# First loads, the splits and the first products of a hybrid mixer, put in another order

## The edit

The loads come in one row: tile 0 whole, prm, k 0 and 1 of the first chunk of x, tile 1 whole, the other six k in three pieces of two, and the weights of dt last. ScalarE and VectorE take their halves of tile 0, two k of x, tile 1, then six k of x; VectorE scales the weights of dt after these. TensorE does 18 warm-up products where it did 10, the first piece of B0, 6 warm-up products, the first piece of B1, and then each later piece for B0 and B1 side by side; dt_chunk(0) comes after them. Within a piece the order is high by high, low by high, high by low. Everything from dt_chunk(1) on stays.

```diff
--- before.py
+++ after.py
@@ -30,7 +30,7 @@
 NT = NPT + 1
 assert PT * NPT == PREFIX
 DTW = 32
-WARM_UP = 10
+WARM_UP, WARM_BETWEEN = 18, 6
 TOK_TILES = [(PT * m, PT) for m in range(NPT)] + [(PREFIX, OWN)]
 
 
@@ -194,11 +194,12 @@
 
     prm_in, wdt_in, x_own_in, pg_in = map(sem, ("prm_in", "wdt_in", "x_own_in", "pg_in"))
 
-    x_half_in = [sem(f"x_half_in{i}") for i in range(6)]
+
+    x_piece_in = [sem(f"x_piece_in{p}") for p in range(KD // 2)]
+    x_half_in = {(c, h): sem(f"x_half_in{c}{h}") for c in (1, 2) for h in range(2)}
     w_in = [sem(f"w_in{s}") for s in range(SLOTS)]
 
     more_in = [sem(f"more_in{j}") for j in range(len(MORE))]
-    first_in = [sem(f"first_in{t}") for t in range(2)]
     first_hi, first_lo = map(sem, ("first_hi", "first_lo"))
     consts = sem("consts")
     hhi_done, h_ready, h_own_ready, sqa_done, sqb_done, sqb_summed, sq_summed = map(
@@ -269,6 +270,10 @@
             return h_done, HALO_TILES.index(TILES[t]) + 1
         return q_done, UNIT_TILES.index(TILES[t]) + 1
 
+    def x_in_for(c, k):
+
+        return x_half_in[c, k // (KD // 2)] if c else x_piece_in[k // 2]
+
     def short_bank(item):
         return 3 + SI[item] % 2
 
@@ -302,21 +307,19 @@
 
         def load_x(c, h):
             ks = slice(KD // 2 * h, KD // 2 * (h + 1))
-            eng.dma_start(x_in[c][:, ks, :], x_chunks[c][:, ks, :]).then_inc(x_half_in[2 * c + h], 16)
-
-        def load_half(t, h):
-            cols = slice(HALF * h, HALF * (h + 1))
-            eng.dma_start(w_raw[:, t, cols], w_tiles[t, :, cols]).then_inc(w_in[t] if h else first_in[t], 16)
-
-
+            eng.dma_start(x_in[c][:, ks, :], x_chunks[c][:, ks, :]).then_inc(x_half_in[c, h], 16)
+
+        def load_piece(p):
+            ks = slice(2 * p, 2 * p + 2)
+            eng.dma_start(x_in[0][:, ks, :], x_chunks[0][:, ks, :]).then_inc(x_piece_in[p], 16)
+
+        load_w(0)
         eng.dma_start(prm[:], params).then_inc(prm_in, 16)
+        load_piece(0)
+        load_w(1)
+        for p in range(1, KD // 2):
+            load_piece(p)
         eng.dma_start(wdt_raw[:], w_dt).then_inc(wdt_in, 16)
-        load_half(0, 0)
-        load_x(0, 0)
-        load_half(0, 1)
-        load_x(0, 1)
-        load_half(1, 0)
-        load_half(1, 1)
         for c in (1, 2):
             for h in range(2):
                 load_x(c, h)
@@ -346,7 +349,7 @@
             if c == 2:
                 eng.wait_ge(prm_in, 16)
                 for h in range(2):
-                    eng.wait_ge(x_half_in[2 * c + h], 16)
+                    eng.wait_ge(x_half_in[c, h], 16)
 
                 a = PREFIX - (KC - 1) - CH[2][0]
                 eng.tensor_tensor(h_own[:], x4[:, :, a:a + HW], prm_col("pre_g", 0, KD).unsqueeze(2).broadcast_to([P, KD, HW]),
@@ -429,8 +432,8 @@
 
             a, w, _ = CH[c]
             for k in ks:
-                if k % (KD // 2) == 0:
-                    eng.wait_ge(x_half_in[2 * c + k // (KD // 2)], 16)
+                if k % (KD // 2 if c else 2) == 0:
+                    eng.wait_ge(x_in_for(c, k), 16)
                 act(h_hi[:, k, a:a + w], x_in[c][:, k, :], ACT.Copy, scale=prm_col("pre_g", k)).then_inc(hhi_done, 1)
 
         def squares(c):
@@ -462,16 +465,16 @@
         def head_half(t, h):
 
             cols = slice(HALF * h, HALF * (h + 1))
-            eng.wait_ge(w_in[t] if h else first_in[t], 16)
+            eng.wait_ge(*loaded(t))
             act(w_hi[:, t, cols], w_raw[:, t, cols], ACT.Copy).then_inc(whi_done if h else first_hi, 1)
 
         head_half(0, 0)
+        head_half(0, 1)
         eng.wait_ge(prm_in, 16)
-        head_in(0, range(4))
-        head_half(0, 1)
-        head_in(0, range(4, KD))
+        head_in(0, (0, 1))
         head_half(1, 0)
         head_half(1, 1)
+        head_in(0, range(2, KD))
         split[0] = 2
         squares(0)
         head_in(1)
@@ -670,13 +673,10 @@
     def _(eng):
         mm = eng.matmul
 
-        def products(s, dst, a, w, first_tile=None, first_chunk=None, ks=range(KD)):
-
-
-            for k in ks:
-                if first_tile is not None and k % 4 == 0:
-
-                    eng.wait_ge(wlo_dve if k else first_lo, first_tile + 1)
+        def products(s, dst, a, w, first_chunk=None):
+
+
+            for k in range(KD):
                 if first_chunk is not None:
 
                     eng.wait_ge(h_ready, KD * first_chunk + k + 1)
@@ -686,19 +686,40 @@
                 last = mm(dst, lo, h_hi[:, k, a:a + w], start=False, stop=(k == KD - 1))
             return last
 
-        def long_chunk(tile, q, ks=range(KD)):
+        def first_products(p, tiles):
+
+            h = p // 2
+            a, w, _ = CH[0]
+            for k in (2 * p, 2 * p + 1):
+                cols = slice(k * P, (k + 1) * P)
+                eng.wait_ge(hhi_done, k + 1)
+                for b in tiles:
+                    eng.wait_ge(whi_done if h else first_hi, b + 1)
+                    mm(ps[:, b, 0:w], w_hi[:, b, cols], h_hi[:, k, a:a + w], start=(k == 0), stop=False)
+            for k in (2 * p, 2 * p + 1):
+                cols = slice(k * P, (k + 1) * P)
+                for b in tiles:
+                    eng.wait_ge(wlo_dve if h else first_lo, b + 1)
+                    mm(ps[:, b, 0:w], w_lo[:, b, cols], h_hi[:, k, a:a + w], start=False, stop=False)
+            for k in (2 * p, 2 * p + 1):
+                cols = slice(k * P, (k + 1) * P)
+                eng.wait_ge(h_ready, k + 1)
+                for b in tiles:
+                    last = mm(ps[:, b, 0:w], w_hi[:, b, cols], h_lo[:, k, a:a + w], start=False, stop=(k == KD - 1))
+                    if k == KD - 1:
+                        last.then_inc(l_done, 1)
+
+        def long_chunk(tile, q):
 
             t, n = TI[tile], LQ[tile, q]
-            if q == 0 and t > 1:
+            if q == 0:
                 eng.wait_ge(*lo_ready(t))
             if n >= 6:
 
                 eng.wait_ge(l_evac, n - 5 if n < 9 else n - 2)
             a, w = CH[q][:2] if tile[0] == "B" else XCH[q]
             bank = n if tile[0] == "B" else n % 3
-            last = products(slot(t), ps[:, bank, 0:w], a, w, t if q == 0 and t < 2 else None, q if t == 0 else None, ks)
-            if ks[-1] == KD - 1:
-                last.then_inc(l_done, 1)
+            products(slot(t), ps[:, bank, 0:w], a, w, q if t == 0 else None).then_inc(l_done, 1)
 
         def halo_tile(tile):
 
@@ -755,20 +776,19 @@
                 last = eng.transpose(ps[:, bY, a:a + w], r_tok[0:w, m:m + 1].broadcast_to([w, P]), ident[0:w, 0:w])
             last.then_inc(spread_done, 1)
 
-        def dt_chunk(c, ks=range(KD)):
+        def dt_chunk(c):
 
             a, w, _ = CH[c]
             eng.wait_ge(wdt_ready, 1)
             if c:
 
                 eng.wait_ge(dtc_evac, c)
-            for k in ks:
-                if k % 4 == 0:
-                    eng.wait_ge(x_half_in[2 * c + k // 4], 16)
+            for k in range(KD):
+                if k % (4 if c else 2) == 0:
+                    eng.wait_ge(x_in_for(c, k), 16)
                 rows = slice(DTW * (k % 4), DTW * (k % 4 + 1))
                 last = mm(ps[rows, bS, 0:w], wdt[:, k, :], x_in[c][:, k, :], start=(k < 4), stop=(k >= 4))
-            if ks[-1] == KD - 1:
-                last.then_inc(dtc_done, 1)
+            last.then_inc(dtc_done, 1)
 
         def turn_dt():
 
@@ -781,12 +801,17 @@
         B0, B1 = ("B", 0), ("B", 1)
         eng.wait_ge(consts, 3)
 
-        for _ in range(WARM_UP):
-            mm(ps[:, bT, 0:P], ident[:], ident[:], start=True, stop=True)
-        for half in (range(KD // 2), range(KD // 2, KD)):
-            dt_chunk(0, half)
-            long_chunk(B0, 0, half)
-        long_chunk(B1, 0)
+        def warm(n):
+            for _ in range(n):
+                mm(ps[:, bT, 0:P], ident[:], ident[:], start=True, stop=True)
+
+        warm(WARM_UP)
+        first_products(0, (0,))
+        warm(WARM_BETWEEN)
+        first_products(0, (1,))
+        for p in range(1, KD // 2):
+            first_products(p, (0, 1))
+        dt_chunk(0)
         dt_chunk(1)
         stats(0)
         long_chunk(B0, 1)
@@ -1106,7 +1131,6 @@
             step(eng.memset(xr[b][:, 0:KS - 1], 0.0))
         step(eng.memset(sp[0][:], -1e4))
         step(eng.memset(wdt[:, :, HEADS:DTW], 0.0))
-        eng.wait_ge(prm_in, 16)
         B0, B1 = ("B", 0), ("B", 1)
 
         def evac_dt(c):
@@ -1122,15 +1146,17 @@
                               ALU.subtract).then_inc(wlo_dve if h else first_lo, 1)
 
 
+        rest_half(0, 0)
+        rest_half(0, 1)
+        eng.wait_ge(prm_in, 16)
+        rest_in(0, (0, 1))
+        rest_half(1, 0)
+        rest_half(1, 1)
+        rest_in(0, range(2, KD))
         eng.wait_ge(wdt_in, 16)
         after()
         eng.tensor_tensor(wdt[:, :, 0:HEADS], wdt_raw[:], prm_col("pre_g", 0, KD).unsqueeze(2).broadcast_to([P, KD, HEADS]),
                           ALU.mult).then_inc(wdt_ready, 1)
-        for h in range(2):
-            rest_half(0, h)
```

(3 more changed lines are left out.)

## The computation

```python
h = rmsnorm(concat([meta, x]), pre_g)
proj = h @ w_in            # split into a_b, a_c, a_x, a_z, b_z, b_x, b_bm, b_cm, b_dt, c_a, c_g, c_z
y_a = a_b * conv3(a_c * a_x) * silu(a_z)
xbc = silu(conv4(concat([b_x, b_bm, b_cm])) + b)
y_b = rmsnorm(ssd_scan(xs, bs, cs, b_dt, ...) * silu(b_z))
y_c = silu(layernorm(conv31(c_a * sigmoid(c_g)))) * silu(c_z)
out = x + rmsnorm(concat([y_a, y_b, y_c]) @ w_out, post_g)
```

## Where the time went without the edit

| | us |
|---|---|
| median of 3 runs (lowest to highest) | 267.61 (267.36 to 268.09) |
| the profiled execution, its own time | 267.46 |
| its span on the slowest core | 265.7 |
| TensorE busy (matmuls) | 253.8, 96% |
| VectorE busy | 220.8, 83% |
| ScalarE busy | 134.7, 51% |
| GpSimd busy | 22.3, 8% |

### One profiled run, no edit

One profiled execution on the slowest core, in us unless ns is written; L12 is line 12 of the kernel. 1 busy time (PEld: TensorE's weight loads), 2 busy tenths in 40 slices (PEclk: granted clock), 3 DMA queues, 4 the chain that ended last, 5 costly groups with the idle time before them and its releaser, 6 DMA issues.

```text
span 265.7 us, 4378 instructions; the slowest of 8 cores (264.5 to 265.7 us)
## 1 busy us (share of the span) xinstructions
PE 253.8 (96%) x1685; PEld 234.6 (88%) x1685; DVE 220.8 (83%) x449; ACT 134.7 (51%) x200; POOL 22.3 (8%) x30
## 2 busy tenths in 40 slices
PE   6599899999999999999999999999999999999991
PEld 6479688999999999999999988998997998887881
DVE  1597976998899977898598899979987849989983
ACT  2696462772697540301213345144386267678943
POOL 3034340000000000000000000000000000012603
PEclk9799999999999999999999999999999999999997
DMA  5999623305520571254067048038115507999932
GB/s 79 327 332 329 240 84 100 137 2 158 168 71 1 158 185 54 52 190 158 0 176 221 1 114 247 36 88 263 47 33 164 200 5 173 297 306 323 297 108 79
DMA packets 11508, 39.87 MB, mean 150 GB/s; under 512 B 1248, under 2 KB 1504, under 8 KB 11488
## 3 DMA queue, kind: packets, MB, share of 16 engines
q1 hardware_dynamic: 11488, 39.60, 48.7%
HBM read 39.07 MB, written 0.52 MB: 149 GB/s over the span
## 4 chain that ended last, share of the span: by engine, by line
PE 75%; DVE 16%; DMA 3%; ACT 3%; issue 1%; SPq 1%; DVEq 0%
PE ps L714 13%; PE ps L686 12%; PE ps L685 11%; PE ps L684 11%; PE ps L880 5%; DVE w_lo L1043 4%; PE ps L728 4%; PE ps L729 3%; PE ps L730 3%; DVE h_lo L1051 3%; DMA x_in<-x_chunk 3%; PE ps L866 3%; DVE x_in L1061 2%; ACT x_in L442 2%; DVE x_in L1058 2%
## 5 line engine op out<-in xcount | busy, mean ns | idle before, releaser
L684 PE MATMUL ps<-h_hi,w_hi 128*128 128x346 f32 (+4 forms) x240 | 80.3, 334 | 0.1
L686 PE MATMUL ps<-h_hi,w_lo 128*128 128x346 f32 (+4 forms) x240 | 77.7, 324 | 0.0
L685 PE MATMUL ps<-h_lo,w_hi 128*128 128x346 f32 (+4 forms) x240 | 77.6, 324 | 0.0
L1043 DVE TENSOR_TENSOR w_lo<-w_raw,w_hi 128x1024 fp32r<-128x1024 f32 x42 | 50.8, 1231 | 4.3 <-ACT w_hi L425 4.3
L684 PEld LDWEIGHTS ps<-h_hi,w_hi 128*128 128x128 f32 x240 | 45.7, 191 | 1.9 <-issue 1.2
L685 PEld LDWEIGHTS ps<-h_lo,w_hi 128*128 128x128 f32 x240 | 45.8, 191 | 0.3
L686 PEld LDWEIGHTS ps<-h_hi,w_lo 128*128 128x128 f32 x240 | 45.7, 190 | 0.4
L425 ACT ACTIVATE w_hi<-w_raw 128x1024 fp32r<-128x1024 f32 x42 | 41.9, 1046 | 0.2 <-DMA w_raw<-w_tiles 0.2
L499 ACT ACTIVATE xs<-xr,prm 128x694 f32<-128x694 f32 (+1 forms) x16 | 13.1, 820 | 54.4 <-DVE xr L1083 54.4
L714 PE MATMUL ps<-h_own,w_raw 128*128 128x130 f32 (+2 forms) x288 | 37.3, 285 | 0.0
L714 PEld LDWEIGHTS ps<-h_own,w_raw 128*128 128x128 f32 x288 | 35.8, 190 | 0.0
(11 more groups left out here) (180 smaller groups left out, 350.2 us busy)
## 6 DMA issues: line engine op xcount, KB each, us to landing
w_raw<-w_tiles SPq DMA_DIRECT2D x60, 512.0 KB, 5.0
x_in<-x_chunk SPq DMA_DIRECT2D x2, 940.0 KB, 14.2
x_in<-x_chunk SPq DMA_DIRECT2D x2, 684.0 KB, 9.9
w_raw<-w_tiles SPq DMA_DIRECT2D x4, 256.0 KB, 8.1
more_raw<-w_tiles SPq DMA_DIRECT2D x2, 512.0 KB, 7.9
x_in<-x_chunk SPq DMA_DIRECT2D x2, 456.0 KB, 8.0
pg<-post_g SPq DMA_DIRECT2D x1, 512.0 KB, 8.6
x_tm<-x_own SPq DMA_DIRECT2D x1, 512.0 KB, 9.5
```

Of the source, the lines that this page charges most:

```text
L684: mm(dst, hi, h_hi[:, k, a:a + w], start=(k == 0), stop=False)
L685: mm(dst, hi, h_lo[:, k, a:a + w], start=False, stop=False)
L686: last = mm(dst, lo, h_hi[:, k, a:a + w], start=False, stop=(k == KD - 1))
L1043: eng.tensor_tensor(halves("lo", s), halves("raw", s), halves("hi", s).bitcast(F32), ALU.subtract).then_inc(wlo_dve, 1)
```

## A guess before measuring

It took the VectorE and ScalarE chain from 19.27 to 41.96 us, not TensorE, to set the pace; sums ending at 21.3 instead of 19.27 us move it whole by +2.0 us, to 269.6 us (268.0 to 270.8).

## Measured

Change in run time: +1.3%.

The changed kernel takes 271.43 us (median of 4 runs, 270.99 to 272.03) against 267.59 us before: a ratio of 1.0134 with a 95% interval of 1.0106 to 1.0161, or 3.84 us slower. The forecast was 269.6 us, in 268.0 to 270.8.

What follows compares the result with a forecast made beforehand.

Steps and rivals of the forecast that it cites:

- The main cause, foreseen: Chunk 0 of x: dt_chunk(0) behind all 48 products of B0 and B1 is done at 17.7 us, delaying squares and sums.
- The path from it: ScalarE's squares of chunk 0 overwrite x, so they wait for dt_chunk(0): done at 19.1 us, ahead of VectorE's sums.
- The size of that delay: Sums of squares of chunk 0 on VectorE: end at 21.3 us where they ended at 19.27 us, +2.0 us.
- the second weight tile: Tile 1 in the load queue: lands at 10.5 to 11 us; after its split, B1's first products at 12 to 12.4 us.
- The step that failed: TensorE up to 41.96 us: whatever it gains it spends waiting for the statistics, since the chain moves as a whole.
- The other way out: Load queue: bulk transfer first starts it over 1 us sooner, later stages have slack: 267.4 us; chance of faster 0.08.

## Looking back

### Why the prediction was wrong

It had the sign and the place, and missed the size: 269.6 us (268.0 to 270.8) was forecast, 271.43 us measured. One move made the loss, the small product of dt placed behind all products of B0 and B1 (the first two weight tiles), and the loss has two halves: the sums of squares behind it came late, and TensorE's clock fell in the wait for them or soon after it. The prediction priced the first half alone.

- **The main cause, foreseen.** The dt product ended at 16.9 us where it had ended at 13.9 us, and the sums of the squares of the first chunk of x ended at 21.1 us where they had ended at 19.3 us. With the dt product moved back up in the changed kernel (and VectorE's scaling of its weights with it, ahead of the last two k of h_lo), the time was 268.14 us, a ratio of 1.0008 to the kernel before, so the new loads, the warm-up and the new order of products make no loss that can be seen. With the dt product alone moved behind the products in the kernel before, the time was 273.70 us. That run confirms the sign and not the size, since TensorE also idled for 4.6 us ahead of its first products there and ran them 0.21 us apart.
- **The path from it, in part wrong.** The prediction led the delay through ScalarE, which squares x in place and must wait until the dt product has read it. That wait was there (4.08 us), but the squares were done at 18.34 us and the sums began at 18.86 us. What came last was VectorE itself, which first copies the dt product out of PSUM and does three small steps that join parts of a constant (dt_join), 1.9 us in all behind the product, where the same four had taken 1.0 us before on that core. The three steps do not read the product and stand behind it only in program order; no run moved them.
- **The size of that delay.** +2.0 us was forecast, and +1.8 us came. Inside it, the second weight tile was put at 10.5 to 11 us; it was being split at 9.25 us, its first products ran at 11.0 us and not at 12 to 12.4 us, and the products were all through at 15.9 us, 0.8 us sooner than forecast. VectorE's small steps, for which the forecast had no term, gave 0.6 us of it back.
- **The step that failed.** The prediction said that what TensorE gains it only spends waiting, since the chain on VectorE and ScalarE moves as a whole. It took the wait for free. On the slowest core TensorE stood idle for 2.34 us, its granted clock fell from 1.00 to 0.50 (from 2.4 to 1.2 GHz) at about 20.7 us, and until 27.5 us its products of 342 columns ran 0.29 us apart where they run at 0.16 us. From 22.1 us on these are 19 products, 0.13 us more each, or 2.5 us. In all TensorE worked 24.4 us from the statistics (its sums over the channels) of chunk 0, the first of x, to those of chunk 2, the last (21.14 to 45.54 us) where it had worked 21.7 us (19.36 to 41.96 us, less 0.9 us of waits), 2.7 us more. The 0.9 us that it had waited before, 0.7 us of it ahead of the statistics of chunk 1, was all the slack there was; the other 1.8 us came on top of the 1.8 us of the late sums. TensorE became the path, and the statistics of chunk 2 came 3.6 us late. That held the other chain back too: ScalarE takes the statistics of chunk 1 ahead of its last four k of h_hi and got them at 34.9 us where it had got them at 31.1 us, and VectorE's last sum began 3.1 us late (44.27 against 41.17 us). With the wait filled with nine warm-up products the clock stayed at 1.00, the statistics of chunk 2 came 1.8 us late, and the time was 270.10 us, inside the range.
- **The signs before the change.** Both terms stood in the profile of the kernel before: the little slack, and a stretch at 0.51 from 9.6 us on, right behind 3.2 us in which TensorE did nothing. From its waits and its stretches (TensorE first, granted clock third from the end):

```profile
PE ps L746 <- DVE x_in L1064: 0.9, 2, 0.7
6.40:9.60 3.20, 0.00 (x0) 0.00 (x1) 0.69 (x1) 0.65 (x2) 0.00 (x0) 1.00 0.98 312
```

- **The price by cores.** In the profiled execution of the changed kernel the clock fell on all eight cores. Four of them ran 17 to 19 products of B0 at the slow pace and started the statistics of chunk 2 at 44.8 to 45.5 us; the other four ran 8 to 11 and started them at 43.2 to 43.9 us, about where all eight have them with the wait filled (43.1 to 43.8 us). The first four ended at 268.6 to 269.2 us, the others at 266.9 to 268.0 us. The time is that of the slowest core, so the long slow stretch is what counts.
- **What the clock does.** In the changed kernel it was 0.50 after the wait of 2.34 us and 1.00 again at 27.5 us. The Trainium skill, page "TensorE: Matmul & The Clock Gate", section "Part 1: The HAM clock gate (the 'warmup' mystery)", says that the array's default is 1.2 GHz, that sustained activity lifts it to 2.4 GHz, and that idling drops it again. This trace agrees. The moment of the change varied between the cores of one execution: the products got to 0.16 us apart after some 6 us on one core and after some 3 us on another, and the mean clock over 24 to 30 us was 0.70 on the slowest core and 1.00 on the one that finished first. The same section of the Trainium skill says that the moment of the change varies from run to run.
- **The other way out.** The rival was that a bulk transfer first would start the queue over a microsecond sooner and that later stages have slack for late squares. The queue was half right: the first bulk transfer was issued at 0.8 us where it had been at 1.7 us, and the split of tile 0 began at 5.2 us, where its first half was split at 8.2 us before. It did not make the kernel faster, since the squares and sums did not wait for data but for the dt product; even with that product moved up, the kernel was only as fast as before. Slack there was none: with the wait filled, the 1.8 us of the sums came through whole to the statistics of chunk 2.

### What to carry to other kernels

An off-path product can be a gate. Before moving one back, list who waits for its operands to be free, here the squares that overwrite x, and also what the engine that takes its result has behind that in its program, here three small steps and the sums on VectorE. And where a move makes TensorE wait, price the wait twice, as the time itself and as the work after it at half clock, and compare the second with the waits that TensorE has left further on, here 0.9 us; an idle stretch that looks free because another engine sets the pace can make TensorE the path.

### What the hardware showed that was not expected

- Around a wait of 2.34 us the granted clock fell to 0.50 on all eight cores of the changed kernel, on the slowest within the wait (at about 20.7 us, the wait ended at 21.14 us) and on core 2 some 1.6 us after its end. On the slowest the way back took until 27.5 us, with TensorE busy all the time from 21.1 us. Such a wait need not do it: in the kernel before with the dt product moved back, all eight cores waited 2.34 or 2.35 us, and on three of them the clock read 1.00 from 18 to 30 us and the products of 342 columns stood 0.16 us apart. What tells the cores apart was not found.
- Products that compute nothing paid: nine of them, 2.27 us of TensorE in a wait, took 1.3 us off the time.
- Two of VectorE's three steps of dt_join, on 16 columns each, took 0.71 and 0.55 us on the slowest core of the changed kernel and the other 0.19 us. The two long ones ended at 18.05 and 18.83 us, 0.04 us after GpSimd's two steps of squares (18.01 and 18.79 us), and with the dt product moved back up they ended 0.03 and 0.05 us after them. That VectorE was held by GpSimd there is read from these ends; no run tested it.
- The granted clock that the profile prints seems to miss the first slow stretch of one kernel. In the kernel before with the dt product moved back, it reads 1.00 from 12 to 14 us while the products of 228 columns stand 0.21 us apart. In the kernel before, such products stand 0.21 us apart where the clock reads 0.50 and 0.11 us apart where it reads 1.00. The distance between the starts of like matmuls tells it there:

```profile
12.00:14.00 2.00, 2.00 (x11) 1.00 0.99 360
```
